# Retention stage: other PSUM banks for values, gate and output products, and another order of work in the last head

## The edit

The values' products go to banks 6, 7, 0, 1 (`VB`) in place of 0, 1, 2, 3. Gate, attention output and output products go to banks 2, 3, 0, 1 (`GB`). In the last head, attention comes ahead of the gate; the mean is issued behind the gate's second tile and the variance behind the first tile of the output product of head 2, both from sums made by GpSimd as in the other heads; the turned reciprocal root is issued behind the fourth tile of that output product, in place of behind its last.

```diff
+        VB, GB = [6, 7, 0, 1], [2, 3, 0, 1]
...
                 for q in gemm_tok(e, ("v", h), w_ret(h) + 4, 4, lambda k, tt: HH[:, k, tt * 128:tt * 128 + 128],
-                                  lambda k, tt: HL[:, k, tt * 128:tt * 128 + 128], xw, [0, 1, 2, 3], lambda tt: (act, ("vv", h, tt))):
+                                  lambda k, tt: HL[:, k, tt * 128:tt * 128 + 128], xw, VB, lambda tt: (act, ("vv", h, tt))):
...
             def gate(h):
-                run(gemm(e, ("g", h), w_ret(h) + 8, 4, 8, hh, hl, xw, L, [0, 1, 2, 3], lambda m: (act, ("sg", h, m))))
+                return gemm(e, ("g", h), w_ret(h) + 8, 4, 8, hh, hl, xw, L, GB, lambda m: (act, ("sg", h, m)))
...
                 for j in range(4):
-                    claim(e, j)
+                    claim(e, GB[j])
...
             def mean(h):
                 claim(e, 4)
-                if h < 3:
-                    e.wait_ge(*pool.of(("osum", h, 3)))
-                    e.matmul(BK[4][:, :], con("one512"), ssq[:, :], start=True, stop=True).then_inc(*pe.up(("mean", h)))
-                else:
-                    for j in range(4):
-                        e.wait_ge(*act.of(("O", h, j)))
-                        mm = e.matmul(BK[4][:, :], con("one512"), r.O[:, j, :], start=(j == 0), stop=(j == 3))
-                    mm.then_inc(*pe.up(("mean", h)))
+                e.wait_ge(*pool.of(("osum", h, 3)))
+                e.matmul(BK[4][:, :], con("one512"), ssq[:, :], start=True, stop=True).then_inc(*pe.up(("mean", h)))
...
             def var(h):
-                if h < 3:
-                    e.wait_ge(*pool.of(("vsum", h, 3)))
-                    token_sums(e, 5, ssq, w, True, True).then_inc(*pe.up(("var", h)))
-                else:
-                    for j in range(4):
-                        e.wait_ge(*act.of(("osq", h, j)))
-                        token_sums(e, 5, pr[j % 2], w, j == 0, j == 3).then_inc(*pe.up(("var3", j), *([("var", h)] if j == 3 else [])))
+                e.wait_ge(*pool.of(("vsum", h, 3)))
+                token_sums(e, 5, ssq, con("one512")[:, 0:1], True, True).then_inc(*pe.up(("var", h)))
...
             qkv(3, lambda: mean(2), lambda: var(2), lambda: turned(2))
-            gate(3)
             attend(3)
-            for m in out(2):
+            for m in gate(3):
                 if m == 1:
                     mean(3)
-                if m == 5:
+            for m in out(2):
+                if m == 0:
                     var(3)
-            turned(3)
+                if m == 3:
+                    turned(3)
             run(out(3))
...
         def ret_act(e):
...
-            hi(e, last_unit(("out", 2), 1, 4) + 2)
-            squares(3)
-            hi(e, last_unit(("out", 2), 5, 4) + 2)
+            gate(3, lambda m: squares(3) if m == 2 else None)
+            hi(e, last_unit(("out", 2), 0, 4) + 2)
             root(3)
...
         def ret_vec(e):
...
-            for m in range(2):
+            for m in range(4):
+                lo(e, last_unit(("g", 3), m, 8) + 2)
+                if m == 2:
+                    centred(3)
+            for m in range(8):
                 lo(e, last_unit(("out", 2), m, 4) + 2)
-                add_to(e, ("out", 2), m, m % 4, X, L, 0, 2)
-            centred(3)
...
+                add_to(e, ("out", 2), m, GB[m % 4], X, L, 0, 2)
+                if m == 1:
                     inverse(3)
...
         def ret_pool(e):
...
-            for h in range(3):
+            for h in range(4):
```

More of the change, by code:

```diff
@@ L671, in attend @@
                         e.wait_ge(*vec.of(("st", h, mt)))
-                        mm = e.matmul(BK[j][:, mt * 128:L], r.vv[:, mt, j * 128:j * 128 + 128], r.St[:, mt, :L - 128 * mt],
+                        mm = e.matmul(BK[GB[j]][:, mt * 128:L], r.vv[:, mt, j * 128:j * 128 + 128], r.St[:, mt, :L - 128 * mt],
                                       start=(mt == 0), stop=(mt == 3))
                     mm.then_inc(*pe.up(("o", h, j)))
-                    bank[j] = (act, ("O", h, j))
+                    bank[GB[j]] = (act, ("O", h, j))
             def mean(h):
                 claim(e, 4)
-                if h < 3:
-                    e.wait_ge(*pool.of(("osum", h, 3)))
-                    e.matmul(BK[4][:, :], con("one512"), ssq[:, :], start=True, stop=True).then_inc(*pe.up(("mean", h)))
-                else:
-                    for j in range(4):
-                        e.wait_ge(*act.of(("O", h, j)))
-                        mm = e.matmul(BK[4][:, :], con("one512"), r.O[:, j, :], start=(j == 0), stop=(j == 3))
-                    mm.then_inc(*pe.up(("mean", h)))
+                e.wait_ge(*pool.of(("osum", h, 3)))
+                e.matmul(BK[4][:, :], con("one512"), ssq[:, :], start=True, stop=True).then_inc(*pe.up(("mean", h)))
                 bank[4] = (vec, ("oc", h, 3))
@@ L690, in var @@
                 claim(e, 5)
-                w = con("one512")[:, 0:1]
-                if h < 3:
-                    e.wait_ge(*pool.of(("vsum", h, 3)))
-                    token_sums(e, 5, ssq, w, True, True).then_inc(*pe.up(("var", h)))
-                else:
-                    for j in range(4):
-                        e.wait_ge(*act.of(("osq", h, j)))
-                        token_sums(e, 5, pr[j % 2], w, j == 0, j == 3).then_inc(*pe.up(("var3", j), *([("var", h)] if j == 3 else [])))
+                e.wait_ge(*pool.of(("vsum", h, 3)))
+                token_sums(e, 5, ssq, con("one512")[:, 0:1], True, True).then_inc(*pe.up(("var", h)))
                 bank[5] = (act, ("oroot", h))
@@ L707, in out @@
                 return gemm(e, ("out", h), w_ret_out(h), 8, 4, lambda k: r.oh[:, k, :], lambda k: r.ol[:, k, :],
-                            lambda e, k: e.wait_ge(*vec.of(("ol", h, k))), L, [0, 1, 2, 3], lambda m: (vec, ("x", ("out", h), m)))
+                            lambda e, k: e.wait_ge(*vec.of(("ol", h, k))), L, GB, lambda m: (vec, ("x", ("out", h), m)))
             qkv(0)
-            gate(0)
+            run(gate(0))
             attend(0)
@@ L714, in ret_pe @@
             run(out(0))
-            gate(1)
+            run(gate(1))
             attend(1)
@@ L718, in ret_pe @@
             run(out(1))
-            gate(2)
+            run(gate(2))
             attend(2)
             qkv(3, lambda: mean(2), lambda: var(2), lambda: turned(2))
-            gate(3)
             attend(3)
-            for m in out(2):
+            for m in gate(3):
                 if m == 1:
                     mean(3)
-                if m == 5:
+            for m in out(2):
+                if m == 0:
                     var(3)
-            turned(3)
+                if m == 3:
+                    turned(3)
             run(out(3))
@@ L753, in vv, with gate @@
                         e.wait_ge(*pe.of(("o", h - 1, 3)))
-                    e.activation(r.vv[:, tt, :], BK[tt][:, :], ACT.Copy).then_inc(*act.up(("vv", h, tt)))
-            def gate(h):
+                    e.activation(r.vv[:, tt, :], BK[VB[tt]][:, :], ACT.Copy).then_inc(*act.up(("vv", h, tt)))
+            def gate(h, beside=lambda m: None):
                 if h == 1:
@@ L762, in gate @@
                     hi(e, last_unit(("g", h), m, 8) + 2)
+                    beside(m)
                     e.wait_ge(*pe.of((("g", h), m)))
@@ L765, in gate @@
                         e.wait_ge(*vec.of(("ol", h - 1, m)))
-                    e.activation(r.sg[:, m, :], BK[m][:, :], ACT.Silu).then_inc(*act.up(("sg", h, m)))
+                    e.activation(r.sg[:, m, :], BK[GB[m]][:, :], ACT.Silu).then_inc(*act.up(("sg", h, m)))
             def attend(h):
@@ L774, in attend @@
                         e.wait_ge(*act.of(("cos", "rope")))
-                    e.activation(r.O[:, j, :], BK[j][:, :], ACT.Copy).then_inc(*act.up(("O", h, j)))
+                    e.activation(r.O[:, j, :], BK[GB[j]][:, :], ACT.Copy).then_inc(*act.up(("O", h, j)))
             def squares(h):
@@ L779, in squares @@
                     e.wait_ge(*vec.of(("oc", h, j)))
-                    if h < 3 and j == 0:
+                    if j == 0:
                         e.wait_ge(*pe.of(("mean", h)))
@@ L783, in squares @@
                         continue
-                    if h < 3 and j == 3:
+                    if j == 3:
                         e.wait_ge(*pool.of(("vsum", h, 1)))
-                    if h == 3 and j >= 2:
-                        e.wait_ge(*pe.of(("var3", j - 2)))
                     e.activation(pr[j % 2][:, :], r.O[:, j, :], ACT.Square).then_inc(*act.up(("osq", h, j)))
@@ L818, in ret_act @@
                     out(h)
-                gate(h + 1)
+                    gate(h + 1)
                 attend(h + 1)
-            hi(e, last_unit(("out", 2), 1, 4) + 2)
-            squares(3)
-            hi(e, last_unit(("out", 2), 5, 4) + 2)
+            gate(3, lambda m: squares(3) if m == 2 else None)
+            hi(e, last_unit(("out", 2), 0, 4) + 2)
             root(3)
@@ L903, in out @@
```

(13 more changed lines are left out.)

## What the kernel has to compute

```python
def retention_mixer(h, pos, w_in, w_out):
    proj = h @ w_in
    q, k, v, g = jnp.split(proj, [RET_QK, 2 * RET_QK, 2 * RET_QK + RET_V], axis=-1)
    q = rotary(q.reshape(bsz, L, RET_HEADS, RET_DK), pos)
    k = rotary(k.reshape(bsz, L, RET_HEADS, RET_DK), pos) * (RET_DK ** -0.5)
    v = v.reshape(bsz, L, RET_HEADS, RET_DV)
    o = retention_chunkwise(q.astype(jnp.float32), k.astype(jnp.float32), v.astype(jnp.float32))
    mu = jnp.mean(o, axis=-1, keepdims=True)
    oc = o - mu
    o = oc * lax.rsqrt(jnp.mean(oc * oc, axis=-1, keepdims=True) + EPS)
    o = o.reshape(bsz, L, RET_V).astype(h.dtype)
    return (jax.nn.silu(g) * o) @ w_out
```

## The kernel as it stood

| what | value |
|---|---|
| time, median of 3 runs | 3140.8 us (3137.95 to 3156.52) |
| profiled execution: time, span | 3146.43 us, 3144.6 us |
| mean granted TensorE clock over the span | 0.962 |
| busy: TensorE, its weight loads | 95%, 79% |
| busy: VectorE, ScalarE, GpSimd | 58%, 35%, 13% |

### One profiled run, no edit

How to read it: one execution, slowest core, us unless ns; L and a number is a source line. 1 busy time by engine, 2 the same in 40 slices (tenths; PEclk the granted TensorE clock), 3 DMA queues, 4 the chain that set the end, 5 groups by cost and what they waited for, 6 DMA issues and landing times. The chain is left out here.

```text
span 3144.6 us, 37640 instructions
## 1 busy us (share of the span) xinstructions
PE 2979.7 (95%) x15080; PEld 2479.0 (79%) x15080; DVE 1809.5 (58%) x2514; ACT 1100.3 (35%) x1569; POOL 402.6 (13%) x385
## 2 busy tenths in 40 slices
PE   5999998999998999999899899999899999999999
PEld 4777776788876878888767778888898887778887
DVE  7355436866675568778534665555774536654444
ACT  3222224323332333223323432333554435542322
POOL 0000001486760100000001000000000102100000
PEclk9999998999998999999898899999999999999999
DMA  6343222455555545555322444345553422023232
GB/s 260 128 139 101 101 94 88 129 162 186 188 199 187 189 165 177 173 169 173 100 74 76 145 136 133 130 138 162 167 182 121 132 94 72 25 88 101 94 98 83
DMA packets 123822, 421.00 MB, mean 134 GB/s; under 512 B 21520, under 2 KB 21520, under 8 KB 122880
## 3 DMA queue, kind: packets, MB, share of 16 engines
q1 hardware_dynamic: 102096, 369.67, 36.8%
q0 software_dynamic: 10480, 39.85, 3.8%
q10 hardware_dynamic: 11072, 9.07, 0.9%
HBM read 401.31 MB, written 19.86 MB: 134 GB/s over the span
## 5 line engine op out<-in xcount | busy, mean ns | idle before, releaser
L121 DVE TENSOR_TENSOR wl<-raw,wh 128x1024 fp32r<-128x1024 f32 x506 | 654.6, 1294 | 582.7 <-ACT wh L118 547.0
L112 PE MATMUL bk<-HH,wh 128*128 128x512 f32 x2176 | 863.8, 397 | 24.8 <-DVE HL L133 14.3
L112 PE MATMUL bk<-HL,wh 128*128 128x512 f32 x2176 | 857.1, 394 | 0.0
L112 PE MATMUL bk<-HH,wl 128*128 128x512 f32 x2176 | 855.6, 393 | 0.0
L118 ACT ACTIVATE wh<-raw 128x1024 fp32r<-128x1024 f32 x506 | 530.9, 1050 | 433.4 <-PE bk L112 420.9
L112 PEld LDWEIGHTS bk<-HH,wh 128*128 128x128 f32 x2176 | 414.8, 191 | 118.5 <-DVE HL L133 16.7
L112 PEld LDWEIGHTS bk<-HH,wl 128*128 128x128 f32 x2176 | 414.5, 191 | 87.7
L112 PEld LDWEIGHTS bk<-HL,wh 128*128 128x128 f32 x2176 | 415.0, 191 | 85.5 <-issue 0.7
L124 DVE CUSTOM_DVE_ANT_0 ttr<-ar,cB 128x1024 f32<-128x1024 f32 x240 | 315.7, 1316 | 2.2
L112 PE MATMUL bk<-gh,wh 128*128 128x512 f32 x704 | 274.5, 390 | 1.1 <-DVE gl L121 1.1
L112 PE MATMUL bk<-gh,wl 128*128 128x512 f32 x704 | 274.1, 389 | 0.0
(11 more groups left out here) (292 smaller groups left out, 3931.2 us busy)
## 6 DMA issues: line engine op xcount, KB each, us to landing
raw<-in_wts_dram SPq DMA_DIRECT2D x506, 512.0 KB, 3.6
ar<-in_ada_dram SPq DMA_DIRECT2D x176, 512.0 KB, 4.2
first<-in_ada_dram SPq DMA_DIRECT2D x16, 512.0 KB, 15.3
F_d<-CA POOLq DMA_DIRECT2D x8, 512.0 KB, 5.4
E_d<-stg POOLq DMA_DIRECT2D x16, 256.0 KB, 5.0
M_d<-K_d POOLq DMA_DIRECT2D x8, 512.0 KB, 10.6
EB<-E_d POOLq DMA_DIRECT2D x8, 512.0 KB, 4.6
EB<-M_d POOLq DMA_DIRECT2D x8, 512.0 KB, 5.2
```

What stands on the lines that cost most here:

```text
L112: return Nothing() if self.e is None else self.e.matmul(*a, **k)
L121: return Nothing() if self.e is None else self.e.tensor_tensor(*a, **k)
```

## Measured

The edit saved 1.4% of the run time.

The changed kernel takes 3101.9 us (median of 4 runs, 3097.68 to 3112.99). The kernel before, timed again beside it, took 3146.98 us (median of 4 runs, 3137.95 to 3156.52). The ratio of the two, from the means of their runs, is 0.9862, 95% interval 0.9838 to 0.9886. Of each kernel one execution is profiled; the one after took 3112.99 us, the slowest of its four, and its span is 3111.2 us.

What follows compares the result with a forecast made beforehand. TensorE, 95% busy, was taken to bound the kernel. Idle time 22.8 + low clock 20 + mean and variance 5.4 - new wait and restart 5 = 43 us saved, giving 3098 us, range 3085 to 3115.

Steps and rivals of the forecast that it cites:

- idle time of the eight waits: Retention stage: TensorE's waits for the rotation of k, the value copies and the add into X would go, 22.8 us.
- low clock around them: Retention stage: each removed wait also saves a restart at low clock, some 2.5 us each, about 20 us over eight.
- mean and variance of the last head: Last head: one product in place of four leaves about a quarter of 3.59 and 3.67 us, saving 5.4 us.
- new wait in the last head: Last head: attention right behind its values costs one wait of the 2.3 us kind and one restart, some 5 us.
- both kinds of bank wait: Retention stage: waits for the rotation of k (14.0 us) and for the value copies (6.9 us) should go whole.
- The way to slower: Each head: TensorE outruns VectorE's weight splits and gated tiles; removed waits return with one restart more, about 3150 us.

## Review

### Why the prediction was right

The main cause: TensorE, 95% busy and the engine that sets the end, no longer stops for PSUM banks that VectorE and ScalarE have still to read. In the retention stage eight waits of 22.8 us in all are gone (14.0 for the rotation of k, 6.9 for the copies of the values, 1.9 for an add into X), and with each of them a stretch of lower clock behind it (0.50 in the 5 us behind the longest wait). With the banks changed alone, the feed-forward block behind the stage starts 35.6 us sooner, out of 44.2 us with the whole change, and the program takes 0.9896 of the time before (0.9876 to 0.9916) against 0.9862 (0.9838 to 0.9886). The forecast was 3098 us; 3101.9 us was measured. The forecast took 43 us from a time before of 3140.8 us; in 19 later runs the kernel before had a median of 3144.86 us, and from there to 3101.9 it is 43.0 us.

Point by point, at the start of the feed-forward block:

| term | forecast, us | measured, us |
|---|---|---|
| idle time of the eight waits | -22.8 | -22.8 |
| low clock around them | -20 | -17.5 |
| mean and variance of the last head | -5.4 | -5.3 |
| new wait in the last head | +5 | +0.8 |
| longer wait for the last head's gated tiles | none | +0.6 |
| sum | -43 | -44.2 |

The first, third, fourth and fifth of the measured terms are read from the lists of waits and the timeline; the low clock is what is left of the sum. Two more waits grew (0.2 to 1.3 us for a weight split in the first head, 9.2 to 9.6 us for the reciprocal in the normalisation), but in front of each TensorE lost about as much less to the low clock, so that the times at which they end hardly moved; both are left out of the table.

- The idle time. It was forecast that both kinds of bank wait would go whole, because the readers of the new banks are done one product earlier. They did: neither is left in the list of waits after. Both halves of the banking are needed. With the values alone moved to banks 6, 7, 0, 1 and the gate and output products left in 0 to 3, two waits for the values' copies stood at 3.3 us each, and the block started 8.5 us later than with the whole change.
- The low clock. It was forecast as 2.5 us behind each of eight waits, the price read behind the 5.0 us wait. The mechanism is right: when the rotation waits were filled with 61 matmuls whose result nobody reads, the granted clock stayed at 1.00 where it had been 0.50, and the block started 10.4 us sooner with all causes of waiting in place. The size was somewhat off: 17.5 us are left of the sum (44.2 - 22.8 - 5.3 + 0.8 + 0.6). An estimate from the granted clock in the kernel before comes close to that. If a stretch loses its length times what its clock lacks to 1, the 8 us behind the four rotation waits (clock 0.68, 0.79, 0.64, 0.63) lost 2.6, 1.7, 2.9 and 3.0 us, those behind the three waits for the values' copies (0.79 each) 1.7 us each, and the 7 us behind the wait for X (0.78) 1.5 us: 16.7 us in all. So one price for all eight was too simple. The longest wait was not the dearest, and the price of one wait is not fixed: behind waits of 2.3 us for the values' copies the clock in the next 5 us was 0.66 in one kernel and 1.00 in another. Nor does the clock fall in waits alone: with the rotation waits filled, it fell to 0.58 while the last head's 32 narrow variance products still ran, which in the kernel before ended at 1.00. What decides between these cases was not tried.
- The Trainium skill's page "TensorE: Matmul & The Clock Gate", section "HAM oscillation — how this bites in real kernels", tells of a kernel that pays the clock's transition again at each of its 32 waits for data. The trace agrees in kind, with 11 matmuls in the 5 us behind the 5.0 us wait and 24 in the same 5 us without it. The Trainium skill's same page says in Part 1 that one kernel measured 6, 11 or 14 slow matmuls at its start. The 0.66 and 1.00 behind equal waits are a spread of the same kind, but in the middle of a kernel.
- The last head. The variance from one sum in place of four, and the mean likewise, went from 7.3 to 2.0 us, as forecast. Against it 5 us were set for a wait of attention right behind the values; 0.75 us came, for the first score tile times the decay, and no restart: behind it the 32 attention products took 8.80 us, as before. The 5 us rested in part on scores of 3.67 us; those were 14 of their 16 matmuls, and all 16 took 4.53 us before the change. The overestimated low clock (2.5 us) and the overestimated new wait (4.2 us) cancelled in part: that the total came nearer than its terms is luck.
- The way to slower, that TensorE would run into VectorE's weight splits and gated tiles (the inputs of the output products) in each head, did not come about. The list after holds 1.3 us of waiting for a weight split, in the first head and ahead of the first changed instruction, and the waits for gated tiles stayed at the last head's four, 8.5 us against 7.9.

### What to carry to other kernels

When TensorE sets the end, look in its list of waits for the engine that still reads a PSUM bank, and rotate the banks so that each product starts in the one that was read longest ago: here two lists of bank numbers, with two banks that had stood unused, gave 35.6 of 44.2 us. Count such a wait as its idle time plus a stretch at half the clock, but give the second part a range (here from about nothing to some 3 us), not the price of one of them. Measure a change of this size at the end of its own stage on the timeline, since the program's time is blurred by stages that the change doesn't touch. But one profiled execution is not exact either: between two kernels that gave TensorE the same work and the same bank waits in the first three heads, the clock alone moved the last head by 5.4 us.

### What was not expected of the hardware

The stretch behind the first layer's feed-forward block (the second layer's mixer and the first part of its feed-forward) has the same code in all kernels here, but its time differs by up to 14.5 us between profiled executions, and the granted clock with it. Before, after, and with the values' banks alone moved, from its start to the same add into X (us, PE busy, PEld busy, DVE, ACT, POOL, PEclk, DMA share, GB/s):

```profile
929.60:1242.90 313.30, 286.59 (x1669) 242.28 (x1668) 194.95 (x259) 107.80 (x138) 31.02 (x43) 0.92 0.55 183
```

```profile
885.40:1213.20 327.80, 298.16 (x1668) 252.45 (x1667) 194.77 (x258) 107.84 (x138) 30.98 (x43) 0.89 0.54 175
```

```profile
893.10:1207.80 314.70, 285.06 (x1669) 241.33 (x1668) 194.88 (x259) 107.92 (x138) 31.00 (x43) 0.92 0.56 182
```

The instruction counts are the same to within one and VectorE's busy time too (195 us). From the first to the second row TensorE's busy time rises by 11.6 us, at the lower clock, and its idle time by 2.9 us. That stretch took 14.5 us more in the profiled execution after than in the one before, while the spans differ by 10.8 us less than the retention stage's 44.2 us; the rest of the program behind that stretch was 3.7 us shorter after. In the three other kernels profiled here it was 317.0 us (the banks alone), 324.5 us (the last head's order alone) and 323.9 us (the rotation waits filled with matmuls). Whether an execution gets a short or a long form by chance, or by the moment at which the stretch begins, was not tried and stays open.
